# Eight input projections moved between the steps of a gated recurrence, and silu in one instruction

**Trace summary.** One profiled execution on the slowest core, in us unless ns is written; L12 is line 12 of the kernel. 1 busy time (PEld: TensorE's weight loads), 2 busy tenths in 40 slices (PEclk: granted clock), 3 DMA queues, 4 the chain that ended last, 5 costly groups with the idle time before them and its releaser, 6 DMA issues.

```text
span 2872.8 us, 36224 instructions
## 1 busy us (share of the span) xinstructions
PE 2592.8 (90%) x14124; PEld 1858.3 (65%) x14124; DVE 1089.5 (38%) x2189; ACT 443.4 (15%) x715; POOL 260.5 (9%) x415
## 2 busy tenths in 40 slices
PE   7977897699999989999878889868999998999994
PEld 7756674555555568888655767555555556788883
DVE  1577304455555221111147760244555541211112
ACT  0322212400000031101022221141000002101002
POOL 0025101300000010000000530031000000100000
PEclk9986799899999979999989569989999998999997
DMA  6410011023332218888721001101233321588883
GB/s 235 141 44 1 17 67 35 1 88 139 130 134 103 88 52 287 308 310 315 278 105 59 1 3 66 50 1 62 107 139 123 134 88 44 207 311 309 313 304 121
DMA packets 59173, 382.25 MB, mean 133 GB/s; under 512 B 7152, under 2 KB 9632, under 8 KB 18336
## 3 DMA queue, kind: packets, MB, share of 16 engines
q1 hardware_dynamic: 47376, 338.19, 33.0%
q0 software_dynamic: 7872, 30.48, 2.9%
q10 hardware_dynamic: 3792, 11.78, 1.1%
HBM read 363.10 MB, written 21.53 MB: 134 GB/s over the span
## 4 chain that ended last, share of the span: by engine, by line
PE 85%; DVE 7%; issue 3%; ACT 2%; DMA 1%; POOL 0%; DVEq 0%; ACTq 0%; POOLq 0%
PE ps L605 37%; PE ps L708 16%; PE ps L715 8%; PE ps L644 6%; PE ps L818 2%; PE ps L755 2%; PE ps L883 2%; PE ps L597 2%; PE ps L899 2%; PE ps L743 1%; PE ps L637 1%; DVE fm_sb L1450 1%; PE ps L917 1%; DVE scr_sb L1450 1%; PE ps L696 1%
## 5 line engine op out<-in xcount | busy, mean ns | idle before, releaser
L605 PE MATMUL ps<-h_sb,ring_sb 128*128 128x512 f32 (+1 forms) x2880 | 798.2, 436 | 2.0 <-ACT scr_sb L1071 2.0
L605 PEld LDWEIGHTS ps<-h_sb,ring_sb 128*128 128x128 f32 x2880 | 442.2, 192 | 349.4 <-issue 346.7
L708 PEld LDWEIGHTS ps<-scr_sb,ring_sb 128*128 128x128 f32 x4096 | 467.3, 192 | 33.4 <-issue 33.4
L708 PE MATMUL ps<-scr_sb,ring_sb 128*128 128x128 f32 x4096 | 467.9, 275 | 3.3 <-ACT scr_sb L1025 3.3
L1340 DVE SCALAR_TENSOR_TENSOR o_sb<-ring_sb,cond_sb,o_sb 128x256 f32<-128x256 f32 x672 | 296.0, 482 | 11.9
L715 PE MATMUL ps<-ring_sb,scr_sb 128*128 128x512 f32 x512 | 231.9, 596 | 1.2 <-DVE scr_sb L1254 1.2
L1266 DVE SCALAR_TENSOR_TENSOR fm_sb<-ps,cs_sb,fm_sb 128x1024 f32 (+1 forms) x48 | 61.6, 1284 | 290.7 <-PE ps L715 290.7
L644 PE MATMUL ps<-ring_sb,h_sb 128*128 128x256 f32 (+1 forms) x832 | 163.9, 359 | 0.0
L644 PEld LDWEIGHTS ps<-ring_sb,h_sb 128*128 128x128 f32 x832 | 145.6, 190 | 17.3
L715 PEld LDWEIGHTS ps<-ring_sb,scr_sb 128*128 128x128 f32 x512 | 92.3, 190 | 95.6 <-issue 94.0
L1019 ACT ACTIVATE scr_sb<-ps 128x640 f32<-128x640 f32 x64 | 45.0, 703 | 684.3 <-PE ps L605 684.3
(11 more groups left out here) (247 smaller groups left out, 2576.5 us busy)
## 6 DMA issues: line engine op xcount, KB each, us to landing
ring_sb<-ws SPq DMA_DIRECT2D x312, 1024.0 KB, 5.0
slot_y<-fm_sb POOLq DMA_DIRECT2D x16, 512.0 KB, 4.9
tmr_sb<-slot_rows POOLq DMA_DIRECT2D x14, 512.0 KB, 4.6
lpa_sb<-lpa ACTq DMA_DIRECT2D x2, 2562.0 KB, 8.5
slot_rows<-zeros POOLq DMA_DIRECT2D x8, 512.0 KB, 8.2
tmr_sb<-wb SPq DMA_DIRECT2D x8, 512.0 KB, 5.7
scr_sb<-wb SPq DMA_DIRECT2D x8, 512.0 KB, 5.6
x_sb<-xT ACTq DMA_DIRECT2D x1, 2560.0 KB, 19.3
```

The costliest lines, as they stand in the source:

```text
L605: mm = pe.matmul(dst[:, lo:hi_], w(k), src(k, lo, hi_), start=(k == 0), stop=(k == n_k - 1))
L708: mm = pe.matmul(dst[:, ft * P:(ft + 1) * P], w[:, k, :], hb[:, k, :], start=(k == 0), stop=(k == KT - 1))
```

**Timings so far.**

- time, median of 3 runs: 2874.25 us (2861.42 to 2877.3)
- span of the profiled execution: 2872.8 us
- TensorE (PE) busy: 2592.8 us, 90%
- VectorE (DVE) busy: 1089.5 us, 38%
- ScalarE (ACT) busy: 443.4 us, 15%
- GpSimd (POOL) busy: 260.5 us, 9%
- chain that ended last: PE 85%, DVE 7%, issue 3%, ACT 2%

**Reference program.**

```python
def pre_mix(x, cond, lw):
    ...
    h = rmsnorm(x, lw['norm1_g']) * (1 + sc1) + sh1
    return split_cols(h @ lw['w_in']), (g1, sh2, sc2, g2)

def hgrn_mixer(hq, hi, hff, hfb, hog, lb, onorm_g, s0):        # branch A
    q = jax.nn.silu(heads(hq))
    ...
    o_f, s_f = hgrn_scan(q, k_f, v, lf_f, s0[:, 0])
    o_b, s_b = hgrn_scan(flip(q), flip(k_b), flip(v), flip(lf_b), s0[:, 1])
    ...
    out = o.reshape(B, L, -1) * jax.nn.silu(hog.astype(jnp.float32))

def latent_layer(x, c, lw, ...):
    hq, hi, hff, hfb, hog, naq, nak, nav, mu, mv, sq, sk, sv, gates = parts
    a_out, _ = hgrn_mixer(hq, hi, hff, hfb, hog, ...)
    b_out = na_latent(naq, nak, nav, ...)
    c_out = chunk_mlp(mu, mv, ...)
    d_out = swa_latent(rope_2d(sq), rope_2d(sk), sv, ...)
```

**Change tried.** Eight projections (nak, naq, sq, mu, two jobs each) leave `mix_in`. They become ten fillers, one for each unit of the recurrence: in each group of four projections, four fillers make the 512 latent columns of one projection, and a fifth makes the 128 context columns of all four. A filler runs in two halves, one between the second and the third fill of scores and one ahead of the outputs; it writes PSUM bank 6, and ScalarE copies it out. To free that bank, the sums use one bank instead of two, and the second unit's scratch moves out of the rows of `fm`. The last projection of `hgrn_in` (the second of hog) runs after the sums and tails of the first unit. Silu is one ScalarE instruction. The addition of the mask to the bias `nab` moves from ahead of the recurrence to behind it. The diff, cut:

```diff
@@ make_plan
-    parts["hgrn_in"] = tm("hff") + tm("hfb") + tm("hi") + fm("hq", HQ) + fm("hog", HOG)
+    early = tm("hff") + tm("hfb") + tm("hi") + fm("hq", HQ) + fm("hog", HOG)
+    parts["hgrn_in"], parts["hgrn_late"] = early[:-1], early[-1:]
+    fillers = []
+    for group in ((("nak", NAK), ("naq", NAQ)), (("sq", SQ), ("mu", MU))):
+        whole = [j for name, dst in group for j in fm(name, dst)]
+        fillers += [Filler("lat", [(j.arg[0], j.arg[1], j.units[0])]) for j in whole]
+        fillers.append(Filler("ctx", [(j.arg[0], j.arg[1], j.units[0]) for j in whole]))
...
-    mix = fm("nak", NAK) + fm("naq", NAQ) + tm("nav") + tm("mv")
+    mix = tm("nav") + tm("mv")
...
-    mix += fm("sq", SQ) + fm("mu", MU)
@@ TensorE
+            def run_filler(l, u, half):
+
+                f = FILLERS[u]
+                if half == 0:
+                    pe.wait_ge(fill_out.sem, fill_out.at(l, u))
...
+                if f.kind == "lat":
+                    w = unit(f.products[0][2])
+                    for k in range(4 * half, 4 * half + 4):
+                        mm = pe.matmul(ps[:, 6, :], w[:, k, :], h[:, k, 0:LAT], start=(k == 0), stop=(k == KT - 1))
+                else:
+                    for c_ in (2 * half, 2 * half + 1):
+                        w = unit(f.products[c_][2])
+                        for k in range(KT):
+                            mm = pe.matmul(ps[:, 6, c_ * P:(c_ + 1) * P], w[:, k, :], h[:, k, LAT:T], start=(k == 0),
+                                           stop=(k == KT - 1))
+                if half == 1:
+                    mm.then_inc(fill_full.sem, 1)
...
+                sums(0)
+                tails(0)
+                run_part(l, "hgrn_late")
                 pe.wait_ge(params_loaded.sem, params_loaded.at(l, 32))
                 pe.wait_ge(small_ready.sem, small_ready.at(l, 1))
-                sums(0)
-                tails(0)
+                free_slots(l, START["hgrn_out"])
                 for u in range(NU):
 
                     if u + 1 < NU:
                         sums(u + 1)
                         tails(u + 1)
-                    for f in range(FILLS):
-                        scores(u, f)
+                    scores(u, 0)
+                    scores(u, 1)
+                    run_filler(l, u, 0)
+                    scores(u, 2)
+                    run_filler(l, u, 1)
                     outputs(u)
@@ ScalarE
                     if name in ("hq", "hog"):
-                        act.activation(fm[:, dst, :], src, ACT.Exp, scale=-1.0).then_inc(neg_exp.sem, 1)
+                        act.activation(fm[:, dst, :], src, ACT.Silu).then_inc(job_out[n % 2].sem, 1)
...
                     act.activation(ex[v], ex[v], ACT.Exp).then_inc(ex_ready.sem, 1)
+                    if u == 0:
+                        run_job(l, START["hgrn_late"], PARTS["hgrn_late"][0])
+                    else:
+                        take_filler(l, u - 1)
+                take_filler(l, NU - 1)
@@ VectorE
-                    dve.tensor_scalar(v, v, 1.0, None, ALU.add).then_inc(*own.step())
-                    dve.wait_ge(*own.last)
-                    dve.reciprocal(v, v).then_inc(*own.step())
-                    dve.wait_ge(*own.last)
-                    dve.tensor_tensor(v, v, src, ALU.mult).then_inc(*own.tell(*out_at(l, n)))
...
+                hgrn(l)
                 v = nab.rearrange("p e (r c) -> p (e r) c", c=HD)
                 dve.tensor_tensor(v, v, c("nam").unsqueeze(1).to_broadcast([P, HEADS * 14, HD]), ALU.add).then_inc(*own.step())
-                hgrn(l)
```

More of the change, by code:

```diff
@@ L80, in __init__ @@
         self.kind, self.arg, self.units = kind, arg, tuple(units)
+class Filler:
+    def __init__(self, kind, products):
+        self.kind, self.products = kind, products
 def make_plan():
@@ L159, in make_plan @@
         n += len(p)
-    return units[:before], group_units, parts, start, read_by, sums
-UNITS0, UNITS_G, PARTS, START, READ_BY, ADA_PAIR = make_plan()
+    filled_by = {x // 2: n + 1 for n, f in enumerate(fillers) for _, _, x in f.products}
+    return units[:before], group_units, parts, start, read_by, sums, fillers, filled_by
+UNITS0, UNITS_G, PARTS, START, READ_BY, ADA_PAIR, FILLERS, FILLED_BY = make_plan()
 PAIRS0 = len(UNITS0) // 2
@@ L171, with filled @@
 assert HEAD_PAIRS % RING == 0
+assert len(FILLERS) == len(HGRN_UNITS)
+def filled(name, dst):
+    return 1 + [n for n, f in enumerate(FILLERS) if f.kind == "lat" and f.products[0][:2] == (name, dst)][0]
 SUMMED = {pair: q for q, pair in ADA_PAIR.items()}
@@ L270, in tell @@
         return sig.sem, 1
-OWN_STEPS = {"act": (7, 0), "dve": (609, 0)}
+OWN_STEPS = {"act": (7, 0), "dve": (609 - 8, 0)}
 def build(nc, A):
@@ L294, in build @@
         o = sb("o", [P, 2, T])
+        odd = sb("odd", [P, LEVELS * 2 * P + BW])
         lpa = sb("lpa", [P, N_LPA])
@@ L371, in build @@
         fm_rows = fm[:, :, :].rearrange("p n t -> p (n t)")
[L372 to L379, removed]
+        ex = [view(scr, 0, LEVELS, 2, P), view(odd, 0, LEVELS, 2, P)]
+        kd = [view(scr, 1792, BW), view(odd, 1792, BW)]
+        eb = [view(scr, at, 2, P) for at in (2048, 3584)]
+        bs = [view(scr, at, 2 * P) for at in (2304, 3840)]
+        kT = [view(scr, at, 2, P) for at in (2560, 4096)]
+        es = [view(scr, at, BW) for at in (2816, 4352)]
+        at_ = [view(scr, at, HEADS, P) for at in (3072, 4608)]
         def halves(lev, w):
@@ L438, in build @@
         f_ready = counted("f_ready", 2)
-        neg_exp = counted("neg_exp", 4)
         NU = len(HGRN_UNITS)
+        fill_full = counted("fill_full", NU)
+        fill_out = counted("fill_out", NU)
         b_full = counted("b_full", NU)
@@ L516, in read_out @@
                 return sums_ready.sem, sums_ready.at(l, SUMMED[pair] + 1)
+            if pair in FILLED_BY:
+                return fill_full.sem, fill_full.at(l, FILLED_BY[pair])
             value = job_full.at(l, READ_BY[pair])
@@ L544, in layer @@
                         d = at // 5 + 1
+                        if d == 0:
+                            sp.wait_ge(o_full.sem, o_full.at(l, NU))
                         if d == 1:
@@ L608, in _ @@
             arrived_pairs = set()
+            def run_filler(l, u, half):
+                f = FILLERS[u]
+                if half == 0:
+                    pe.wait_ge(fill_out.sem, fill_out.at(l, u))
+                for _, _, x_ in f.products:
+                    pair = x_ // 2
+                    if pair not in arrived_pairs:
+                        pe.wait_ge(arrived[pair % RING].sem, arrived[pair % RING].at(l, 16 * (pair // RING + 1)))
+                        arrived_pairs.add(pair)
+                if f.kind == "lat":
[10 more added lines that the diff above has]
+                    mm.then_inc(fill_full.sem, 1)
             def run_job(l, n, j, g=None):
@@ L650, in run_job @@
                     a = j.arg
-                    name = ("sk", SK) if a == SK else ("sq", a)
-                    if (job_at("mix_in", "fm", name) - n) % 2:
-                        pe.wait_ge(*out_of(l, job_at("mix_in", "fm", name)))
+                    if a == SK:
+                        pe.wait_ge(*out_of(l, job_at("mix_in", "fm", ("sk", SK))))
+                    else:
+                        pe.wait_ge(fill_out.sem, fill_out.at(l, filled("sq", a)))
                     mm = pe.matmul(dst[:, 0:LAT], c("perm"), fm[:, a, 0:LAT], start=True, stop=True)
@@ L771, in sums @@
                         pe.wait_ge(f_ready.sem, f_ready.at(l, 2))
-                    if u >= 2:
-                        pe.wait_ge(b_out.sem, b_out.at(l, u - 1))
+                    if u >= 1:
+                        pe.wait_ge(b_out.sem, b_out.at(l, u))
                     for a in range(2):
-                        mm = pe.matmul(ps[:, 4 * (u % 2), a * P:(a + 1) * P], lf[:, i, d * BW + a * P:d * BW + (a + 1) * P],
+                        mm = pe.matmul(ps[:, 4, a * P:(a + 1) * P], lf[:, i, d * BW + a * P:d * BW + (a + 1) * P],
                                        c("decay", 2, P)[:, d, :], start=True, stop=True)
@@ L784, in tails @@
                         pe.wait_ge(kT_ready.sem, kT_ready.at(l, u))
-                    pe.matmul(ps[:, 1, 0:BW], c("tail", 2, P)[:, d, :], lf[:, i, d * BW:(d + 1) * BW], start=True,
+                    pe.matmul(ps[:, 5, 0:BW], c("tail", 2, P)[:, d, :], lf[:, i, d * BW:(d + 1) * BW], start=True,
                               stop=True)
                     for a in range(2):
-                        mm = pe.transpose(ps[:, 1, BW + a * P:BW + (a + 1) * P],
+                        mm = pe.transpose(ps[:, 5, BW + a * P:BW + (a + 1) * P],
                                           kk[:, i, d * BW + a * P:d * BW + (a + 1) * P], c("ident"))
@@ L792, in score_bank @@
                 def score_bank(k, par):
-                    return (2, 5)[k % 2] + par
+                    return 2 * (k % 2) + par
                 def scores(u, f):
@@ L928, in _ @@
```

(48 more changed lines are left out.)

**Outcome.** Change in run time: -5.1%.

The changed kernel takes 2727.74 us (median of 4 runs, 2718.64 to 2730.03), the kernel before 2873.74 us beside it (4 runs, 2861.42 to 2877.3). The ratio is 0.9494, with a 95% interval of 0.9474 to 0.9514: 146 us faster.

A forecast was written before the change was run, and what follows sets the result against it. TensorE was taken to become the limit in the recurrence. Per layer, -69.5 (stage behind) + 28 (recurrence) - 12 (first scores) = -53.5 us, for two layers -107, so 2767 us, range 2735 to 2802.

The forecast's parts named there:

- Projections leave the stage behind the recurrence: Behind the recurrence: eight half-width projections, pieces of 34.88 and 34.61 us, leave the stage, 69.5 us less in each layer.
- TensorE becomes the limit inside it: In the recurrence: filler halves of about 3.5 us exceed either wait (1.00 and 2.40 us), so TensorE sets the time.
- The clock there is at full speed: Late in the recurrence the granted clock was 0.50; with TensorE filled, full speed was expected.
- The rival in which the clock stays at half: In the recurrence: clock stays half, filler 14 us, unit 26, kernel some 2970 us; slower had chance 0.03.
- The step that failed: Recurrence unit: 8.98 + 6.95, some 16 us; first scores to last output about 155 us instead of 127, 28 given back.
- The forecast's own case at full clock: In the recurrence: with TensorE filled at full speed, a unit takes 8.98 + 6.95, some 16 us.
- The smaller term: Head of each layer: first scores at about 184 instead of 195.73, 12 us earlier, as sums run ahead of the last projection.

**Why the forecast had the direction and missed the size.**

**The main cause.** The change makes the kernel 146 us faster (ratio 0.9494), mainly because projections run inside the recurrence of branch A. There they fill TensorE's waits for VectorE, and they bring its granted clock from 0.61 of full speed, a mean of its levels of 1.2 and 2.4 GHz, to 1.00. Before, layer one's recurrence took 127.2 us, 104.8 of them busy and 22.4 in waits; after, it took 136.8 us, all busy, 73.2 of them in projections and 63.6 in its own work. So of 73.2 us of projections 22.4 went into the waits, 41.2 were paid back by own work that became shorter, and 9.6 lengthened the recurrence: the clock gave more than the waits. The first layer's second unit, from output product to output product, went from 12.38 us (8.98 us of own work and 3.40 us of waits) to 13.88 us (6.62 us of own work and 7.26 us of projection). There the waits gave 3.40 us and the faster clock 2.36 us. In the later units, at a clock of 0.50, the period had been 13.84 us (from 281.64 to 295.48), as in these two rows of TensorE's timeline before; there the projections cost next to nothing:

```profile
281.64 1.12 PE L835 MATMUL ps<-scr_sb,tmr_sb 128*64 128x128 f32 x8 [1.49 <-DVE scr_sb L1443]
...
295.48 1.12 PE L835 MATMUL ps<-fm_sb,tmr_sb 128*64 128x128 f32 x8 [1.49 <-DVE fm_sb L1443]
```

With the projections run behind the recurrence instead, and all else as changed, the clock fell back to 0.68 and 0.53 in the two layers and the kernel took 2837.33 us. With useless products put into the gaps of that kernel, some 94 us of them, the clock was 1.00, a unit's own work was 6.61 us, and the kernel took 2806.27 us: more work, and 31 us less time. Nothing else differed between those two kernels, which shows that filling TensorE's gaps is what brings the full clock and the shorter products.

**What was right.** Projections leave the stage behind the recurrence, and TensorE becomes the limit inside it, without a gap (136.81 us busy of 136.81). The clock there is at full speed, as forecast. From the last output product to the first product of attention it is 140.2 us before and 73.2 after in layer one, and 142.2 and 71.9 in layer two: 67.0 and 70.4 us less for a forecast of 69.5 in each. The rival in which the clock stays at half, with some 2970 us, did not come about.

**The step that failed.** The forecast took the unit's own work on TensorE as 8.98 us and added 6.95 us of filler to get some 16 us. It expected full clock after the change and still used a duration measured partly at half clock. The stretch it read has a mean clock of 0.78 (208 to 220 us), and its sums took 1.22 us where 0.71 is what full clock gave. Measured: 6.62 + 7.26 = 13.88 us. First scores to last output took 136.8 us and not 155, so in the two layers it grew by 9.6 and 9.0 us and not by 28 each: 37 us of difference, against the 39 us by which the forecast missed. Its slow rival did restate the unit: 26 us less 14 of filler leaves 12 us of own work, near the 12.35 us that a unit at a clock of 0.50 shows (13.84 less 1.49 of wait). The forecast's own case at full clock was not restated in that way.

**The smaller term.** The forecast put the first scores of layer one at 184, 12 us earlier than before; they came at 180.0, 15.8 us earlier. In layer two, counted from the end of layer one's attention, they came 14.9 us earlier. From the end of the last projection to the first scores the time fell from 18.6 to 2.2 us in both layers; TensorE had not quite done nothing in the 18.6 us, as the forecast had it, since 4.9 us of sums and tails lay in them. With the measured terms of both layers the sum is -137.4 us for the stage behind the recurrence, +18.7 for the recurrence and -30.7 for the first scores, which gives 2725 us, 3 below the measured median; the four runs of the changed kernel are spread over 11 us. Attention, with unchanged instructions, took 115.3 us after (clock 0.75) and 111.2 us before (0.83) in layer one, but 109.4 (0.83) and 111.9 (0.80) in layer two, so it shows no steady cost of the change.

**How the gain divides.** The head is what the change does ahead of the first scores: the order of the last projection and the first sums, silu in one instruction, and the mask addition moved away. With the projections in the gaps but the head of before, the kernel took 2762.46 us, 109 us less than the 2871.65 us of the kernel before beside it; with the new head and the projections behind the recurrence, 34 us less. The two add up to 143 us, nearly the whole gain. Of the head, putting back the order alone costs about 11 us by the medians (2738.40 us), and putting back silu and mask addition as well 24 us more; the trace of the first of these two runs puts over 17 us on the order, so this division stays open. Silu in one instruction has a price on ScalarE: it loads tables 51 times instead of 45, 1.28 us each, on an engine that is busy 17% of the span.

The Trainium skill's page "TensorE: Matmul & The Clock Gate", section "What's actually happening", says that the throttled clock is the default and that activity releases it. The trace agrees: layer one's recurrence had 0.61 with waits of at most 2.4 us at a time, and 1.00 when they were filled, with useful products or with useless ones.

**What to carry to other kernels.**

A stage of small products between waits on a slower engine can lose twice on TensorE: once in the wait, and again because the granted clock falls and the stage's own products take longer. Before work is moved into such a stage, restate its rows at the clock that is expected afterwards: take the duration of the same product from a stretch at full clock. Here a unit's own work went from 12.35 us at a clock of 0.50 to 6.62 us at 1.00, a little over half. Independent products served as filler, with 512 columns or with 128; they may be longer than the wait they fill, since the faster clock pays for part of them.

**What had not been expected.**

Added work that nobody uses made a kernel faster: five products of 512 columns in each of 20 units, 94 us in all, took the median of the kernel with the projections behind the recurrence from 2837.33 to 2806.27 us. That it would be faster was one of two theories put down before, with some 20 us; it was 31. And the clock of the recurrence is not the same in two layers that run the same instructions: 0.68 and 0.53 in the kernel with the projections behind, which made 124.2 and 132.3 us of it, while with full gaps both layers took 136.81 us, and with useless products 112.03 and 112.01 us.

TensorE's busy share does not tell of this. In the kernel before it was busy for 25.53 of 30 us at a clock of 0.50 (280 to 310 us), and the busy time itself was stretched by that clock.
